# A rewritten first stage in a one-core fp32 transformer-layer kernel: gate product unsplit, filter spectra by parity, first head's q in a place and a bank of its own

### What does this kernel compute?

```python
def _adaln(cvec, w_mod, b_mod):
    m = jax.nn.silu(cvec) @ w_mod + b_mod            # (2048) @ (2048 x 12288)
    return jnp.split(m[..., None, :], 6, axis=-1)
...
h = _rmsnorm(s, p['norm_pre_mix']) * (1.0 + sc_a) + sh_a
proj = h @ p['w_in']
qkv = jax.nn.silu(_dwconv(proj[..., COL_K:COL_BETA], p['conv_qkv']))
k = _l2norm(_heads(qkv[..., COL_K:COL_V]))
v = _heads(qkv[..., COL_V:COL_Q]).astype(jnp.float32)
q = _l2norm(_heads(qkv[..., COL_Q:COL_BETA])) * (GDN_HEAD_DIM ** -0.5)
beta, g = _gdn_gates(proj[..., COL_BETA:COL_Z], p['a_log'], p['dt_bias'])
...
filt = _hyena_filter(L, ...)                          # small MLP, then (256 x 64) @ (64 x 2048)
taps = jnp.concatenate([hf, jnp.zeros((1, C), filt.dtype), hb[:0:-1]], axis=0)
K = jnp.fft.rfft(taps, n=2 * L, axis=0)
y = jnp.fft.irfft(U * K[None], n=2 * L, axis=1)[:, :L]
```

### What does the change do?

- Gates: their weights are no longer split. They are loaded as before (1 MB, now after tile 15), packed by ACT into 32 columns per k (w_gates), and PE multiplies them as plain fp32 with xc, four k at a time in four column groups (`gates_part(i)`, i = 0 to 3, each waits for h_hi of its four k). ACT copies the four sums to rms, and one more product (`gates_sum`) adds them.
- Spectra: the taps are laid out by parity, so that PE makes eight products (even and odd part) in place of sixteen. ACT copies the odd one, DVE adds and subtracts (`kri_pair`).
- `rows_to_columns` is four transposes, and DVE sums the four row groups (`TENSOR_REDUCE`).
- The order of parts between the tiles is new.
- q of head 0: it is split right behind the last h part, into a place that k no longer occupies (k is in place 1, v in 3, q in 0), and its product goes to F[1] (G[4]), so that it doesn't wait for k's copy.
- `late_row` is moved from ahead of "tok" to the end of head 0, and pr(4) of head 0 ahead of "tok".
- POOL's loads for `first_chunk` wait for parts of the gates' product too.

```diff
-        H0, Hf = Phase("head0", 3, 1, [2, 1, 0], [0, 3, 0]), ...
+        H0, Hf = Phase("head0", 3, 1, [2, 1, 0], [1, 3, 0]), ...
...
+        def head_bank(p, j):
+            return (O[0], O[1], F[1])[j] if p is H0 else O[p.split[j] % 2]
...
-            n, b = TOK if kind in "kv" else SEQ, O[p.split[j] % 2]
-            if k0 == 0:
+            n, b = TOK if kind in "kv" else SEQ, head_bank(p, j)
+            if k0 == 0 and p is not H0:
                 wait_count(pe, evac, tile_number(p, i, j) - 1)
...
+            pe.matmul(G[3 + b % 3][:, :], dft_f[:, part, t], ab[:, part, t, n * 512:(n + 1) * 512],
+                      start=True, stop=True).then_inc(fl_pe, 1)
...
-            pr(0); pr(1); pr(2); pr(3); late_row(); scan("z0"); inv("tok"); scan("s0"); uh(); pr(4); ...
+            pr(0); pr(1); pr(2); pr(3)
+            if p is Hf:
+                pr(4)
+            scan("z0"); inv("tok"); scan("s0"); uh()
...
-                    last = pe.matmul(G[1][:, b * 2:(b + 1) * 2], rows[:, b * P:(b + 1) * P], sel[:], start=True, stop=True)
+                    last = pe.transpose(G[1][:, b * P:(b + 1) * P], rows[:, b * P:(b + 1) * P], IDN)
...
+            def gates_part(i):
+                if i == 0:
+                    pe.wait_ge(gw_packed, 1)
+                pe.wait_ge(h_hi, 4 * i + 4)
+                for g in range(4):
+                    last = pe.matmul(G[2][32 * g:32 * g + 32, :], gw[:, 4 * i + g].rearrange("p a r -> p (a r)"), xc[:, 4 * i + g], start=(i == 0), stop=(i == 3))
+                last.then_inc(gparts, 1)
+
+            def gates_sum():
+                pe.wait_ge(gparts_out, 1)
+                pe.matmul(G[2][0:64, :], gsel[:].rearrange("p a q r -> p (a q r)"), rr[:, 2], start=True, stop=True).then_inc(gsum, 1)
...
-            chunk(2, lambda: spectra(0, 2), lambda: spectra(2, 3), lambda: spectra(3, 5), lambda: spectra(5, 7))
-            chunk(3, lambda: spectra(7, 8), lambda: spectra(8, 10), lambda: spectra(10, 11), lambda: spectra(11, 13))
-            chunk(4, lambda: spectra(13, 15), lambda: spectra(15, 16), lambda: gates_part(0, 2), lambda: gates_part(2, 4))
-            chunk(5, lambda: k_part(0, 2), lambda: k_part(2, 4), lambda: gates_part(4, 6), lambda: gates_part(6, 8))
-            chunk(6, lambda: k_part(4, 6), lambda: k_part(6, 8), lambda: gates_part(8, 10), lambda: gates_part(10, 12))
-            chunk(7, lambda: k_part(8, 10), lambda: k_part(10, 12), lambda: v_part(0, 2))
+            chunk(2, lambda: spectra(0, 1), lambda: spectra(1, 2), lambda: spectra(2, 3), lambda: spectra(3, 4))
+            chunk(3, lambda: None, lambda: spectra(4, 5), lambda: spectra(5, 6), lambda: spectra(6, 7))
+            chunk(4, lambda: spectra(7, 8), lambda: None, lambda: gates_part(0), lambda: k_part(0, 2))
+            chunk(5, lambda: k_part(2, 4), lambda: gates_part(1), lambda: k_part(4, 6), lambda: k_part(6, 8))
+            chunk(6, lambda: v_part(0, 2), lambda: v_part(2, 4), lambda: v_part(4, 6), lambda: v_part(6, 8))
+            chunk(7, lambda: gates_part(2), lambda: k_part(8, 10), lambda: k_part(10, 12))
             rows_to_columns(7)
-            v_part(2, 8)
-            gates_part(12, KT_N).then_inc(w_used, 1)
+            v_part(8, 12)
+            gates_part(3)
             k_part(12, KT_N)
-            v_part(8, KT_N)
+            gates_sum()
+            v_part(12, KT_N)
             first_chunk(0)
             gates_pe(pe, 1)
...
             h_part(3)
-            tile_done(act, GA, 0, 0)
+            split_hi(act, H0, 0, 2)
+            act.wait_ge(gparts, 4)
+            act.copy(rr[:, 2], G[2][:, :]).then_inc(gparts_out, 1)
+            act.wait_ge(gsum, 1)
             act.wait_ge(gates_dve, 1)
...
             h_rest(3)
+            split_lo(v, H0, 0, 2)
             v.drain()
             v.memset(gb[0:48], 0.0).then_inc(gates_dve, 1)
```

More of the change, by code:

```diff
@@ L137, in host_constants @@
     C, S = np.cos(t * w), np.sin(t * w)
+    by_parity = np.concatenate([np.arange(0, SEQ, 2), np.arange(1, SEQ, 2)])
+    c["c_dft_front"] = np.stack([C, S])[:, by_parity, :P].reshape(2, 2, P, P).transpose(2, 0, 1, 3).astype(f).copy()
+    mirrored = np.concatenate([np.arange(P), np.arange(SEQ - 1, P - 1, -1)])
+    C, S = C[:, mirrored], S[:, mirrored]
     tile = lambda a: a.astype(f).reshape(2, P, SEQ).transpose(1, 0, 2)
@@ L693, in filter_dft_pe @@
         def filter_dft_pe(pe, q, t):
[L695 to L700, removed]
-            last = pe.matmul(G[3 + q % 3][:, :], dft_f[:, part, t, f * P:(f + 1) * P], ab[:, part, t, n * 512:(n + 1) * 512],
-                             start=(t == 0), stop=(t == 1))
-            if t:
-                last.then_inc(fl_pe, 1)
+            part, n, b = q // 2, q % 2, 2 * q + t
+            if b == 0:
+                pe.wait_ge(fl_dve, 12)
+            if b >= 3 and t == 0:
+                pe.wait_ge(odd_out, (b - 3) // 2 + 1)
+            elif b >= 3:
+                pe.wait_ge(kri_made, (b - 3) // 2 + 1)
+            pe.matmul(G[3 + b % 3][:, :], dft_f[:, part, t], ab[:, part, t, n * 512:(n + 1) * 512],
+                      start=True, stop=True).then_inc(fl_pe, 1)
         def hyena_forward(pe, q):
@@ L788, in late_row @@
                     for b in range(4):
-                        last = pe.matmul(F[1][:, b * 2:(b + 1) * 2], rows[:, b * P:(b + 1) * P], sel[:], start=True, stop=True)
+                        last = pe.matmul(F[0][:, b * 2:(b + 1) * 2], rows[:, b * P:(b + 1) * P], sel[:], start=True, stop=True)
                     last.then_inc(rows_t, 1)
-            pr(0); pr(1); pr(2); pr(3); late_row(); scan("z0"); inv("tok"); scan("s0"); uh(); pr(4); scan("k1"); pr(5); inv("dec")
+            pr(0); pr(1); pr(2); pr(3)
+            if p is Hf:
+                pr(4)
+            scan("z0"); inv("tok"); scan("s0"); uh()
+            if p is not Hf:
+                pr(4)
+            scan("k1"); pr(5); inv("dec")
             scan("z1"); pr(6); scan("s1"); inv("dT"); pr(7); pr(8); scan("k2"); inv("kT"); inv("qT"); pr(9); inv("kk")
@@ L1717, in filter_sums_dve, with kri_pair @@
             last.then_inc(fl_dve, 1)
+        def kri_pair(v, q):
+            part, n = q // 2, q % 2
+            even, o = G[3 + 2 * q % 3][:, :].rearrange("p (c n) -> p c n", c=2), odd[:, q % 2].rearrange("p (c n) -> p c n", c=2)
+            v.wait_ge(odd_out, q + 1)
+            v.tensor_tensor(kri_f[part][:, 0, 2 * n:2 * n + 2], even, o, addv)
+            a, b = (even, o) if part == 0 else (o, even)
+            v.tensor_tensor(kri_f[part][:, 1, 2 * n:2 * n + 2], a, b, subv).then_inc(kri_made, 1)
         @block.vector
@@ L2170, in _ @@
             for j in range(4):
-                if j < 2:
-                    g.wait_ge(h_lo, (8, KT_N)[j])
-                elif j == 3:
+                if j < 3:
+                    g.wait_ge(h_lo, (8, 12, KT_N)[j])
+                    g.wait_ge(gparts, (2, 3, 4)[j])
+                else:
                     g.wait_ge(kri_out, 32)
```

97 lines of the change are left out of this document (50 added, 47 removed).

### Where does the old version spend its time?

How to read it: one execution, slowest core, us unless ns; L and a number is a source line. 1 busy time by engine, 2 the same in 40 slices (tenths; PEclk the granted TensorE clock), 3 DMA queues, 4 the chain that set the end, 5 groups by cost and what they waited for, 6 DMA issues and landing times.

```text
span 1656.4 us, 26896 instructions
## 1 busy us (share of the span) xinstructions
PE 1610.9 (97%) x10074; PEld 1405.0 (85%) x10074; DVE 1148.9 (69%) x1699; ACT 770.3 (47%) x1285; POOL 117.3 (7%) x214
## 2 busy tenths in 40 slices
PE   6998999999999999999998999999999999999997
PEld 2356999999998998999997888888888888888886
DVE  4827889899898997777777555555555555655665
ACT  3436465564646556433346444444444444343331
POOL 1001010110101110000110000000000000111110
PEclk9998999999999999999999999999999999999998
DMA  9996344353544435234992454454445447877872
GB/s 368 419 361 231 122 169 153 130 189 116 167 141 144 162 126 185 102 103 166 340 342 119 153 202 172 183 203 190 170 197 203 176 178 246 281 249 251 283 248 91
DMA packets 83067, 332.59 MB, mean 201 GB/s; under 512 B 8073, under 2 KB 24538, under 8 KB 56668
## 3 DMA queue, kind: packets, MB, share of 16 engines
q1 hardware_dynamic: 63168, 262.44, 43.1%
q0 software_dynamic: 19408, 67.77, 12.3%
q10 hardware_dynamic: 396, 1.10, 0.3%
HBM read 327.09 MB, written 4.19 MB: 200 GB/s over the span
## 4 chain that ended last, share of the span: by engine, by line
PE 83%; DMA 7%; DVE 5%; ACT 2%; DVEq 1%; issue 1%; ACTq 0%; SPq 0%
PE o L502 21%; PE g L509 10%; PE o L509 9%; PE g L514 5%; PE o L514 5%; DMA w_mod_tile_o<-in_w_mod_t 4%; DMA w_mod_raw<-in_w_mod_t 3%; PE g L594 2%; PE g L525 2%; PE o L525 2%; PE g L526 2%; PE o L527 2%; PE o L526 2%; PE g L527 2%; PE g L605 2%; DVE w_mod_sum_o L1534 1%
## 5 line engine op out<-in xcount | busy, mean ns | idle before, releaser
L464 DVE TENSOR_TENSOR w_lo<-w_raw,w_hi 128x2048 fp32r<-128x2048 f32 x202 | 462.5, 2290 | 201.7 <-ACT w_hi L459 201.3
L459 ACT CAST w_hi<-w_raw 128x2048 fp32r<-128x2048 f32 x203 | 388.6, 1914 | 217.7 <-PE o L527 73.9
L509 PE MATMUL o<-h_hi_lo,w_hi 128*128 128x512 f32 x688 | 166.9, 391 | 2.0 <-DVE h_hi_lo L2068 2.0
L509 PE MATMUL g<-h_hi_lo,w_hi 128*128 128x512 f32 x704 | 167.9, 391 | 0.0
L502 PE MATMUL o<-h_lo,w_hi 128*128 128x256 f32 (+1 forms) x864 | 152.1, 318 | 0.0
L509 PEld LDWEIGHTS g<-h_hi_lo,w_hi 128*128 128x128 f32 x704 | 129.4, 188 | 25.1
L502 PE MATMUL o<-h_hi,w_hi 128*128 128x256 f32 (+1 forms) x864 | 149.3, 318 | 1.2 <-ACT hy_x L1264 1.2
L509 PEld LDWEIGHTS o<-h_hi_lo,w_hi 128*128 128x128 f32 x688 | 126.5, 188 | 27.3 <-DVE h_hi_lo L2068 1.5
L502 PE MATMUL o<-h_hi,w_lo 128*128 128x256 f32 (+1 forms) x864 | 147.9, 315 | 0.0
L502 PEld LDWEIGHTS o<-h_hi,w_hi 128*128 128x128 f32 x864 | 121.0, 190 | 9.2 <-ACT hy_x L1264 1.4
L502 PEld LDWEIGHTS o<-h_lo,w_hi 128*128 128x128 f32 x864 | 121.8, 192 | 7.9 <-issue 0.8
(11 more groups left out here) (405 smaller groups left out, 2710.7 us busy)
## 6 DMA issues: line engine op xcount, KB each, us to landing
w_raw<-in_w_ff_t SPq DMA_DIRECT2D x88, 1024.0 KB, 5.8
w_raw<-in_w_heads_t SPq DMA_DIRECT2D x56, 1024.0 KB, 4.9
w_mod_raw<-in_w_mod_t SPq DMA_DIRECT2D x32, 1024.0 KB, 11.2
w_raw<-in_w_down_t SPq DMA_DIRECT2D x32, 1024.0 KB, 6.9
w_mod_piece_h<-in_w_mod_t POOLq DMA_DIRECT2D x112, 256.0 KB, 3.6
w_raw<-in_w_out_t SPq DMA_DIRECT2D x16, 1024.0 KB, 8.3
w_mod_tile_o<-in_w_mod_t POOLq DMA_DIRECT2D x16, 1024.0 KB, 9.7
w_mod_piece_d<-in_w_mod_t POOLq DMA_DIRECT2D x64, 256.0 KB, 6.0
```

The costliest lines, as they stand in the source:

```text
L459: e.copy(whi[p.split[j]][:], raw[p.raw[j]][:]).then_inc(hi_ready, 1)
L464: e.tensor_tensor(wlo[p.split[j]][:], raw[p.raw[j]][:], whi[p.split[j]][:].bitcast(F32), ALU.subtract).then_inc(lo_ready, 1)
L509: return e.matmul(o[:, :], a, xs.rearrange("p q n -> p (q n)"), start=first, stop=False)
```

### How long did it take before?

| | us |
|---|---|
| median of 3 runs | 1659.94 |
| the runs | 1661.95, 1659.55, 1659.94 |
| span of the profiled execution, first to last instruction | 1656.4 |
| PE busy in the span | 1610.9 (97%) |
| DVE busy | 1148.9 (69%) |
| ACT busy | 770.3 (47%) |
| mean granted TensorE clock | 0.993 |

### What was expected?

It took the DMA to bound up to tile 24, PE to T, then the ACT and DVE chain. 2.4 + 2.5 + 0.55 + 1.5 - 0.5 = 6.4 us on 1659.94 gave 1666 us, range 1660 to 1671.

### Did it help?

New time over old: 1.0044, so close to no change.

The changed kernel takes 1667.72 us (median of 9 runs, 1663.44 to 1669.65) against 1660.01 us of the kernel before (9 runs, 1657.22 to 1662.40). The ratio is 1.0044, with a 95% interval of 1.0033 to 1.0055: **slower by 7.3 us**, 5.5 to 9.1. The forecast was 1666 us, 6 us slower.

What follows compares the result with a forecast made beforehand.

Steps and rivals of the forecast that it cites:

- Up to tile 24: Before tile 24 the DMA ends last: 8.1 us less PE work gains nothing; the smaller table brings the tile 0.6 us sooner.
- a rule: Skill's clock rule: lighter PE work adds a fall ahead of tile 18, mostly absorbed; sum about 7.0 in place of 6.4.
- Tile 24 to T: Behind tile 24 PE idles 4.6 us for v's w_lo: T 2.4 us later, plus 2.5 us for a clock fall.
- T: The end of tile 31's matmuls, 111.98 us before; forecast 114.4, before the 2.5 us for the clock.
- Behind T: ACT and DVE chain after tile 31: 0.55 us longer to k's convolution, plus 1.5 us waiting for the gates' sums.
- Head 0: Start and end of head 0: old slow stretch gone, A's transpose 1.4 us sooner; late_row costs 0.9 at the end.
- The sum: Whole front: 2.4 + 2.5 + 0.55 + 1.5 - 0.5 = 6.4 us slower, 1666 us.
- the slowest rival: Each restart takes 8.3 us: 4.1 for 2.5, 2.7 for 1.5, and 2 more; 12 us, 1672; chance 0.05.
- A premise that was wrong: Clock estimate: a gap of 2.9 us left the clock at 1.00, while gaps of 4.6 and 5.64 us brought it down.
- The clock stayed up: Rival: clock stays at 1.00 in both new gaps, so only 2.4 us slower, 1662.4, same; chance 0.2.
- The faster rival: Front's end: PE's backlog ends last, so less PE work closes the 5.64 us gap; 1650.6 us; chance 0.1.

Runs made afterwards that it cites:

- The kernel before with its clock held: Kernel before plus five matmuls of no use to the result ahead of late_row, in PE's 5.64 us idle: 1658.95 us, 0.9999.
- the best version: Changed kernel with both VectorE reorders, next head's weight casts ahead of k's and v's tanh, and useless matmuls in four PE idle stretches: 1655.61 us, 0.9985.
- v's low part first: Changed kernel with v's low part made on DVE ahead of chunk 5's adaLN columns and scales: 1660.47 us, 1.0006 of before.
- both reorders: Changed kernel with v's low part ahead of the adaLN columns and the gates' memset ahead of q's low part on DVE: 1659.89 us, 0.9999 of before.
- the memset first: Changed kernel with the memset of the gates' rows ahead of q's low part on DVE: 1665.54 us, 1.0044 of before.
- q's split back: Changed kernel with the split of head 0's q back behind the gates' activations on ACT and DVE: 1665.56 us, 1.0033 of before.
- late_row back: Changed kernel with late_row back ahead of "tok" in head 0 and pr(4) behind it: 1665.99 us, 1.0039 of before.
- the early casts: Changed kernel with both VectorE reorders, plus ACT's casts of the next head's weights ahead of k's and v's tanh: 1659.64 us, 0.9996 of before.

### Why was the prediction right, point by point?

**Up to tile 24.** Right: 7.4 us less PE work ahead of it moved it from 91.05 to 90.58, as far as the smaller table explains. The forecast was 90.4. What its sum did not count on is the fall of the clock ahead of tile 18, which it gave only as the consequence of a rule. The tile takes 1.94 us in place of 1.06 behind a wait of 4.15 us for its DMA. The Trainium skill, TensorE: Matmul & The Clock Gate, "HAM oscillation — how this bites in real kernels", describes this, a tile that starts at the low clock because the engine has waited for a DMA, and the trace agrees at tile 18. The fall cost nothing here, since the wait for tile 24 absorbed it, as the forecast had it for that case.

**Tile 24 to T.** Right in place, cause and size. The idle was foreseen at 4.6 us and measured at 4.58, w_lo's end at 96.5 and 96.72, T at 114.4 and 2.5 more for the clock, 116.9, and measured at 117.37: +5.4 us for a forecast of +4.9. That this is the cause is shown from both sides, 6.3 us off the change and 6.1 us onto the kernel before. That the clock's share of it is about 2 us is shown by the T of 115.4 with PE kept busy, although v's product began 0.7 us later there.

**Behind T.** Right in its two places, too small in size. DVE's chain ends at T + 43.0 where it ended at T + 39.6, +3.4 us for a forecast of +2.05. Up to k's convolution it lost 1.4 us for 0.55: T + 20.8 for a forecast of T + 20.0, because the memset began at T + 11.0 and not at T + 10.55 and PE's slow transposes took the rest. The wait for the gates' sums added 2.0 us for 1.5 (2.18 against 0.17 before). The prediction's own numbers, sums ready 7 us behind T + 19.2 and wanted at T + 24, would have given 2.2. That q's split only changes sides as far as k's convolution is shown by the run that undid it; what it costs is the idle that it makes, as the forecast said.

**Head 0.** "Net 0.5 us back" was 1.4 us back for the old slow stretch less 0.9 us for late_row. Both halves came as forecast, read as the lag of the change behind the kernel before at the same step. The lag falls by 1.6 us, from 8.8 at the end of DVE's product on q to 7.2 at the transpose of A. late_row brings it from 8.15 to 9.05. The kernel before with its clock held shows the same relief, 1.6 us from the same product to the same transpose. What the sum had at nothing lies between the two: PE idled 2.86 us ahead of the product behind v_tok, which was ACT's, the clock fell from 167.2 to 170.7, and the lag grew by 0.6 us behind A's transpose and by 0.4 at 189 us, where PE waited for ACT.

**The sum.** By the traces it is 5.4 + 3.4 - 1.6 + 0.9 + 0.9 = 9.0 us at the end of head 0, where the prediction had 4.9 + 2.05 - 1.4 + 0.9 = 6.45. No term had the wrong sign, but three were too small: T by 0.5 us, the chain behind T by 1.4, and the slow clock in head 0, put at nothing, by 0.9. The medians say 7.3, nearer to the forecast than the traces are. That nearness is partly luck, as the two profiled executions lie 3.4 us further apart than the medians. A slip in the recorded sums: the terms of the slowest rival give 11.3 us and not 12.

**A premise that was wrong.** The forecast took from the earlier trace rows that a gap of 2.9 us leaves the clock at 1.00. In the changed kernel the same gap, at the same step, was followed by 3.4 us at half clock (stretches):

```profile
651.60:654.50 2.90, 0.02 (x1) 0.00 (x0) 2.81 (x6) 0.43 (x2) 0.00 (x0) 1.00 0.00 0
655.40:658.80 3.40, 3.40 (x18) 3.40 (x17) 0.58 (x3) 3.40 (x13) 0.00 (x0) 0.51 0.94 376
```

It changed nothing in the two gaps that the sum counts, which are longer. But the new gap of 2.86 us in head 0 is of this length, and the 0.9 us that the sum lacks begin with the fall behind it.

**The rivals.** The clock stayed up in neither new gap. The faster rival decided from PE's backlog being the last to end; it was not, as the earlier trace rows had it. What remains open: whether the 2.3 us that q's early split costs in the traces are there in the medians too (1.8, not told from nothing), and which of the small steps of the best version bring its gain.

### What carries over to other kernels?

Work that is taken off a full engine is worth nothing ahead of a point where a transfer ends last; what such a rewrite does to the time is decided by the order of what it leaves, above all by the first instruction in a queue that now needs something that used to be made with time to spare. Before a product is moved forward, look up when its operands are made and what stands ahead of their maker: here one line in DVE's order was worth 6 us, though only part of the 10 us that DVE idled just ahead could be used, because v's high part was ready only at 90.86. And where runs of one kernel spread over 6 us because the clock falls in different gaps, a single trace shows the mechanism but not the gain.

### What was not expected of the hardware?

- The same idle of PE (2.46 us ahead of gates_part(3)) was followed by a fall to half clock in some traces and by none in others. Two (v's low part first, and both reorders) show the fall and five (the change, the memset first, q's split back, late_row back, the early casts) do not. Both reorders and the early casts run the same instructions up to there, so the code alone doesn't decide it. The gap of 2.9 us at some 645 us, the same in all 14 traces, was followed by a fall in 10 of them.
- A half-clock stretch in which PE is busy throughout does not cost what the clock takes from PE. Holding the clock through it gave the kernel before 1.4 us in the trace, of 3.7, and nothing that the medians can tell (0.9999), while holding it in the change's stretches gave 3.5 us by the medians. The busy share of PE doesn't tell them apart. What does is how long PE idles, in the run with the clock held, for other engines' results right behind the stretch.
